# Paged attention of a decoder step: one read of page numbers per chunk, then its eight key loads and its eight value loads

### What is the reference?

```python
DEC_BATCH, DEC_SEQ, PAST_LEN, PAGE_SIZE, H_F, D_F = 8, 8, 4096, 128, 8, 64
# cache_fox_k / cache_fox_v: (N_POOL, PAGE_SIZE, H_F, D_F); page_table: int32 (DEC_BATCH, 32)
k_all = jnp.concatenate([past_k, fk], axis=1)
v_all = jnp.concatenate([past_v, fv], axis=1)
c_all = lax.cumsum(lf_all, axis=1)
# for each block of queries
s = jnp.einsum('bqhd,bkhd->bhqk', qi, k) * scale + c_q - c_k      # masked causally
p = jax.nn.softmax(s, axis=-1)
o = jnp.einsum('bhqk,bkhd->bqhd', p, v)
```

### What does the change do?

Before, the loop ran over chunks 0 to 30: it read two lists of page numbers, that of the next chunk for keys and that of the present one for values, and alternated four key loads (next chunk), four value loads (this chunk), four key loads, four value loads; the values of chunk 31 followed behind the loop. After, the values of chunk 0 come first; then a loop over chunks 1 to 31 reads one list, begins the chunk's eight key loads, and then its eight value loads, four at a time. The waits of each load on its buffer are the same.

```diff
-                def pages(c):
-                    return pages_of(g, c * CH)
-
-                with sp.Fori(0, CHUNKS - 1) as c:
-                    ahead, now = pages(c + 1), pages(c)
+                def load_keys(c, at):
+                    for s in range(CH):
+                        sp.wait_ge(k_turned, (c - 1) * CH + (s + 1))
+                        sp.dma_start(k_in[:, s, :], keys[at[s]].rearrange("t h d -> t (h d)")).then_inc(k_ok[s], 16)
+
+                def load_values(c, at):
                     for half in range(2):
-                        for s in range(half * QUAD, (half + 1) * QUAD):
-                            sp.wait_ge(k_turned, c * CH + (s + 1))
-                            sp.dma_start(k_in[:, s, :], keys[ahead[s]].rearrange("t h d -> t (h d)")).then_inc(k_ok[s], 16)
                         sp.wait_ge(valued, c * 8 + (4 * half + 4))
                         for s in range(half * QUAD, (half + 1) * QUAD):
-                            sp.dma_start(v_in[:, s, :], values[now[s]].rearrange("t h d -> t (h d)")).then_inc(v_ok[s], 16)
-                final = pages(CHUNKS - 1)
-                for half in range(2):
-                    sp.wait_ge(valued, 8 * (CHUNKS - 1) + 4 * half + 4)
-                    for s in range(half * QUAD, (half + 1) * QUAD):
-                        sp.dma_start(v_in[:, s, :], values[final[s]].rearrange("t h d -> t (h d)")).then_inc(v_ok[s], 16)
+                            sp.dma_start(v_in[:, s, :], values[at[s]].rearrange("t h d -> t (h d)")).then_inc(v_ok[s], 16)
+
+                load_values(0, pages_of(g, 0))
+                with sp.Fori(1, CHUNKS) as c:
+                    at = pages_of(g, c * CH)
+                    load_keys(c, at)
+                    load_values(c, at)
```

### What did one profiled run look like?

How to read it: one execution, slowest core, us unless ns; L and a number is a source line. 1 busy time by engine, 2 the same in 40 slices (tenths; PEclk the granted TensorE clock), 3 DMA queues, 4 the chain that set the end, 5 groups by cost and what they waited for, 6 DMA issues and landing times. The chain is left out here.

```text
span 3405.2 us, 60144 instructions
## 1 busy us (share of the span) xinstructions
PE 3125.6 (92%) x22058; PEld 2828.6 (83%) x22058; DVE 1256.1 (37%) x2337; ACT 975.5 (29%) x1945; POOL 926.8 (27%) x827
## 2 busy tenths in 40 slices
PE   7999998997898998788999899999895999998997
PEld 6999998996896898555888766666694999998997
DVE  6433333324307332555111133333445433333335
ACT  5333332001101111344100144444335333332002
POOL 0444442333120221022111111111072444442331
PEclk8999999998898999899999999999897999999998
DMA  6222224211102212211111388888542222214212
GB/s 224 77 75 75 75 82 146 96 57 33 33 25 64 56 38 66 99 51 42 38 50 37 99 292 288 295 285 297 181 116 96 77 75 75 75 63 171 96 57 80
DMA packets 305421, 362.60 MB, mean 106 GB/s; under 512 B 19232, under 2 KB 204012, under 8 KB 303988
## 3 DMA queue, kind: packets, MB, share of 16 engines
q1 hardware_dynamic: 301012, 352.12, 31.8%
q0 software_dynamic: 4256, 8.40, 0.8%
HBM read 314.24 MB, written 46.20 MB: 106 GB/s over the span
## 5 line engine op out<-in xcount | busy, mean ns | idle before, releaser
L801 PE MATMUL u_b<-xc_hi_f,u_w_hi 128*128 128x272 f32 x2464 | 715.0, 290 | 36.7 <-DVE br L900 15.3
L801 PE MATMUL u_b<-xc_lo_f,u_w_hi 128*128 128x272 f32 x2464 | 714.7, 290 | 0.0
L801 PE MATMUL u_b<-xc_hi_f,u_w_lo 128*128 128x272 f32 x2464 | 714.0, 290 | 0.0
L801 PEld LDWEIGHTS u_b<-xc_hi_f,u_w_hi 128*128 128x128 f32 x2464 | 466.6, 189 | 38.4 <-issue 38.3
L801 PEld LDWEIGHTS u_b<-xc_hi_f,u_w_lo 128*128 128x128 f32 x2464 | 466.0, 189 | 0.0
L801 PEld LDWEIGHTS u_b<-xc_lo_f,u_w_hi 128*128 128x128 f32 x2464 | 465.9, 189 | 0.0
L770 POOL TENSOR_TENSOR u_w_lo<-br,u_w_hi 128x512 fp32r<-128x512 f32 x231 | 299.1, 1320 | 338.2 <-ACT u_w_hi L822 338.2
L900 DVE TENSOR_TENSOR br<-br,u_b 128x272 f32<-128x272 f32 x440 | 184.4, 436 | 552.8 <-PE u_b L801 545.9
L834 ACT COPY br<-u_b 128x272 f32<-128x272 f32 x352 | 126.5, 385 | 424.6 <-PE u_b L801 423.4
L1082 DVE SCALAR_TENSOR_TENSOR br<-f_acc,br 128x1092 f32 x80 | 103.6, 1294 | 325.0 <-PE f_acc L214 325.0
L822 ACT CAST u_w_hi<-br 128x512 fp32r<-128x512 f32 x238 | 148.4, 624 | 93.7 <-PE u_b L801 82.2
(11 more groups left out here) (447 smaller groups left out, 6298.8 us busy)
## 6 DMA issues: line engine op xcount, KB each, us to landing
br<-cache_fox_k SPq DMA_DIRECT2D x256, 256.0 KB, 5.1
br<-cache_fox_v SPq DMA_DIRECT2D x256, 256.0 KB, 6.1
hid_d<-br SPq DMA_DIRECT2D x44, 544.0 KB, 3.2
mem<-w_ffn_down SPq DMA_DIRECT2D x80, 256.0 KB, 2.9
mem<-w_out SPq DMA_DIRECT2D x24, 512.0 KB, 4.1
mem<-w_ffn_gate SPq DMA_DIRECT2D x11, 1024.0 KB, 5.7
br<-w_ffn_up SPq DMA_DIRECT2D x11, 1024.0 KB, 5.4
br<-w_ffn_gate SPq DMA_DIRECT2D x11, 1024.0 KB, 5.7
```

The lines of the kernel that those rows point to most:

```text
L801: mm = nc.tensor.matmul(dst, wt[:, q, k, :], src[:, q, k, :], start=(k == 0 and x == 0 and q not in (3, 6)), stop=(k == H - 1 and x == 2), ...
```

### How fast was the old version?

| what | before |
|---|---|
| median of 3 runs (lowest to highest) | 3402.86 us (3401.0 to 3404.48) |
| the profiled execution: its own time / its span | 3406.99 us / 3405.2 us |
| mean granted TensorE clock | 0.955 |
| the paged stage, from 1930 to 2420 us: TensorE busy / DMA share / GB/s | 458.97 us / 0.84 / 284 |
| in it: SyncE's waits for TensorE before key loads (L2910) / value loads (L2913) | 1.5 us, 3 times / 1.0 us, 2 times |
| one key page / one value page, 256 KB each: median from issue to landing | 5.1 us / 6.1 us |

### Did it help?

Change in run time: +6.4%.

The changed kernel takes 3617.34 us (median of 4, 3615.58 to 3626.23) against 3401.93 us for the kernel before on the same chip: ratio 1.0638, 95% interval 1.0625 to 1.0651, 6.4% slower, 215 us.

What follows compares the result with a forecast made beforehand. The prediction took SyncE to pace TensorE, which after the change would stand waiting for keys begun behind values. Long stands 179, short ones 21, clock 35, less 20 us of waits: 215 us more, 3618 us, range 3565 to 3680.

Steps and rivals of the forecast that it cites:

- a moved wait: In SyncE's load order: keys of an even quad u now stand behind values of quad u-1, which wait for products of u-3.
- the keys were begun ahead of any wait for values' buffers: In the kernel before: keys of quad u+2 were begun as soon as quad u was turned.
- Four value starts, half of the old hole, and a landing make a stand: TensorE before turning an even quad: waits 1.88 us starts, 3.0 us list read, 2.5 us landing; 7.4, say 7.8 us.
- 23 long stands: Quads 4, 6, then three per sequence: TensorE meets the full 7.8 us wait 23 times, 179 us.
- 7 short ones of 3 us at sequence starts: At seven sequence starts a step without a quad hides more than half the wait: 7 times 3 is 21 us.
- The clock halves behind long stands: TensorE's granted clock falls from 0.99 to 0.50; 1.5 us allowed for each long stand, 35 us.
- 20 us of waits come back: In the stage: a shorter SyncE chunk takes away about 20 us of waits, subtracted from the added time.
- The other side: If keys arrived in time, TensorE's about 0.9 us idle per chunk goes, 28 us: 3375 us; chance 0.03 faster by over 0.2%.

### Why was the prediction right?

The main cause, as forecast: a moved wait, not the reads. The changed kernel took 3617.34 us against 3401.93 us. SyncE starts loads in program order, and the keys of every even quad u now stand behind the values of quad u-1, which wait for the products of quad u-3; TensorE issues those products directly before it needs the keys (away from a sequence's start). TensorE's waits for keys rose from 3.6 to 182.7 us, and SyncE's waits ahead of value loads from 5.7 to 329.4 us. The order was tried apart from the reads twice. With the new order and still two reads per chunk the kernel took 3697.8 us, 295 us more than before. With the old order and one read per chunk, written out without a loop, it took 3368.17 us, and no wait for keys was left; with the new order written out in the same way, and the list read early, it took 3578.52 us, 210 us more.

Point by point:

- *Before, the keys were begun ahead of any wait for values' buffers.* Not exactly, but without harm to the forecast. In the old order, too, all key loads but the first four stood behind value loads, and these waited for the products of quad u-5, which were long done: SyncE waited 5.7 us ahead of value loads in the whole stage. For even quads the change brought that event two quads closer, from u-5 to u-3.
- *Four value starts, half of the old hole, and a landing make a stand: 1.88 + 3.0 + 2.5 = 7.4 us, say 7.8.* Right. The trace shows 1.76 us of starts, 3.23 us of reading one list, 2.68 us to the first key, and stands of 7.8 us.
- *23 long stands, and 7 short ones of 3 us at sequence starts: 200 us.* The sum was near, 179 us of added waits, but the count was wrong. A spare step lies between products and turn at two quads per sequence, not one: the first quad of a sequence, and also the third, because the values ahead of its keys wait for the last quad of the sequence before, with a step between those products and its own turn. The trace has 16 stands near 7.8 us and 14 places with shorter waits: about 4 us at each third quad, about 2.4 us and up to 1.7 us more at the first two quads of a sequence.
- *The clock halves behind long stands, 35 us.* Too small as a sum. TensorE was busy 51 us longer, with the granted clock of the stage at 0.82 instead of 0.98; about 63 us, if the waits for values that lay inside its busy time before are taken out. For the long stands alone the sum was near, with 16 at about 2.4 us each in place of 23 at 1.5: with matrix products that nobody reads put into the 16 of them, as many as fit, the kernel took 3590.44 us, 27 us less, all of it from TensorE's other work; with twice as many, which filled the stands and overran them, that work was 39 us shorter. The rest, some 24 us, is put down to the shorter waits, where the forecast had nothing: behind them, too, the granted clock fell to 0.50 (from 2396 to 2400 us, behind a wait of 4.1 us). That they cost as much was not tried. The Trainium skill (TensorE: Matmul & The Clock Gate, "HAM oscillation — how this bites in real kernels") describes a kernel that waits for a DMA in each tile, is throttled in each wait and starts each tile at the low clock; this trace agrees, with 0.50 in the stand and 0.61 in the window behind it.
- *20 us of waits come back.* Near, though the 11.1 us and 3.6 us that the forecast named would not have covered it: the idle time before products with values was 11 us, and about 12 us more lay inside their busy time (81.5 us before, 69.8 us after).

179 + 63 - 23 = 219 us in the profiled execution, where 200 + 35 - 20 = 215 us were forecast: waits that were counted too high and a clock term that was too low cancelled, and the exact hit is luck; the range is what the reasoning earned.

- *The other side: if keys came in time, 3375 us.* This was the price of the gain that the order hid: one read per chunk in the old order, written out without a loop, gave 3368.17 us. The reads did pace the kernel before: SyncE took 15.06 us per chunk, 6.05 us of it for two lists, and hardly ever waited. In the changed kernel a saved read is worth even more, 80 us (3697.8 with two, 3617.34 with one), but only because it now lies on the path of the stands.

What stays open: whether the old order gains in the same way inside a loop; only the written-out form was run. The hole for one list was 3.11 us without a loop and 3.23 us with one, so a like gain is to be expected, but it is not shown.

### What carries over to other kernels?

One engine started the transfers of two streams here, in program order, so its waits for the values' buffers (329.4 us in all) delayed the key loads, however free the keys' buffers were. Before merging or regrouping loads, write down for each load the newest event that any load ahead of it waits for, and compare it with the moment its data are needed. The Trainium skill (DMA: Bandwidth & Descriptors, "Rules for kernel authors") advises to issue a DMA early and wait for it late; here the loads issued two quads ahead cost 3.6 us of waits, and the same loads begun after the last products 182.7 us.

### What was not expected of the hardware?

Reading eight page numbers into SyncE's registers took 3.23 us, about 0.4 us each, more than starting four page loads (1.76 us). In the changed kernel a key page begun 3.2 us behind four value pages was ready 2.68 us after its start; with the list read early one begun 0.2 us behind them was ready after 4.46 us. And 56 products of 128x128 in f32, put in to keep TensorE busy, ran as 112 instructions of 0.114 us each.
